# Attention blocks: weight casts behind the heads, keys first, queries in two halves, norm squares ahead of row copies

### Which function is being tuned?

```python
# router of the experts, 4 groups x 8 experts
p_grp = softmax(h @ w_rg + b_rg); le = h @ w_re + b_re          # 1024 x 4, 1024 x 32

# attention block 0: 8 heads, two 64-wide score maps per head
h = rmsnorm_2(x, norm1_g[0]) * (1.0 + scale1) + shift1
q, k, v = split(h @ a_w_qkv, 3)                                  # 1024 x 3072; rope on 16 of 64 features
o = softmax(q1 @ k1.T) @ v - lam * softmax(q2 @ k2.T) @ v        # per head
o = rmsnorm_2(o, subln_g) * (1.0 - lam_init)                     # per head
x = x + gate1 * (o @ a_w_o)                                      # 1024 x 1024
h = rmsnorm_2(x, norm2_g[0]) * (1.0 + scale2) + shift2
x = x + gate2 * swiglu(h, f_w_in[0], f_w_out[0])                 # D_FF = 2816

# attention block 1: 8 query heads of 128 features, 2 key heads, 2 value heads
q, k, v = split(h @ b_w_qkv, ...)                                # 1024 x (1024 + 256 + 256)
q = axial_rope(rmsnorm_2(q, qnorm_g)); k = axial_rope(rmsnorm_2(k, knorm_g))   # per head of 128
o = softmax(q @ k.T * 128 ** -0.5) @ v
x = x + gate1 * (o @ b_w_o)                                      # then norm and swiglu, as above
```

### What does the change do?

- `load` of `b_w_qkv`: keys and values (columns 1024 to 1535) first, then the queries' two halves; the order of the outputs, copies and casts goes with it.
- Block 1, keys: row sums of squares on VectorE as before; inverse root, the two multiplications and rope on GpSimd.
- Block 1, queries: copied, squared, normed and rotated in two halves of four heads. The roots are a `Sqrt` on ScalarE and a reciprocal on VectorE, here and for block 0's output norm (both were `pow` on GpSimd).
- First cast and subtraction of `a_o` and `b_o`: inside the loop over the heads, at heads 4 and 5.
- Squares for the norm behind the output projection: ahead of the copy of the turned `ada` rows on ScalarE; the turn of row group 8 moves to the end of block 1's heads.
- The router's weights and biases are asked for before GpSimd waits for the merged mixer; the last scatter of the experts signals each PSUM bank by itself, and VectorE's sums wait bank by bank.

```diff
@@ block.sync
-                g = plan["b_qkv"] + j
-                load(slot(g, KC, 512), kxn(a["b_w_qkv_2"][0])[:, :, j * 512:(j + 1) * 512], g)
+                g, c0 = plan["b_qkv"] + j, (j + 2) % 3 * 512
+                load(slot(g, KC, 512), kxn(a["b_w_qkv_2"][0])[:, :, c0:c0 + 512], g)
@@ block.gpsimd: the four loads of the router, moved up to here
             root(mst[:, 24:32], mst[:, 8:16], mst[:, 16:24], P, LN_EPS, hm_rstd)
+            pool.dma_start(wr[:, :, 0:NG], a["w_rg"][0].rearrange("(c p) n -> p c n", p=P)).then_inc(wr_in, 16)
...
             pool.wait_ge(merged, 1)
@@
             store_rows(6)
             load_bias(7)
-            pool.wait_ge(o_var, 1)
-            root(hst[:, 32:48], hst[:, 0:16], hst[:, 16:32], P, RMS_EPS, o_rstd)
@@
             pool.wait_ge(o_var, 2)
-            root(hst[:, 40:56], hst[:, 0:16], hst[:, 20:36], P, RMS_EPS, o_rstd)
-            pool.wait_ge(o_var, 3)
-            root(hst[:, 56:60], hst[:, 16:20], hst[:, 36:40], P, RMS_EPS, o_rstd)
+            root(hst[:, 56:60], hst[:, 48:52], hst[:, 52:56], P, RMS_EPS, k_rstd)
...
+            step(pool.tensor_tensor(kv_, kv_, hst[:, 56:60]..., ALU.mult))
+            step(pool.tensor_tensor(kv_, kv_, qkg[:, 1:2, :]..., ALU.mult))
+            for a_ in range(2):
...
+                for w, (x_, y_) in enumerate(((x1, cos), (x2, sin), (x2, cos), (x1, sin))):
+                    step(pool.tensor_tensor(t4[w], x_, y_, ALU.mult))
+                step(pool.tensor_tensor(x1, t4[0], t4[1], ALU.subtract))
+                ins = pool.tensor_tensor(x2, t4[2], t4[3], ALU.add)
@@ block.tensor
-                scatter(False, True, 1, 1).then_inc(moe_full, 1)
+                for t in range(TT):
+                    for n in range(2):
+                        last = pe.matmul(acc[2 * t + n][:, :], pw[:, 1, n, t * P:(t + 1) * P], ysb[:, n, :], start=False, stop=True)
...
-            turned()
             norm_feature(3, x)
@@
-            pe.wait_ge(rope_done, 3)
-            for t in range(TT):
-                for u in range(2):
+            pe.wait_ge(k_ready, 1)
+            fill([(ksb[:, t, kv * P:(kv + 1) * P], kv * S + t * P) for t in range(TT) for kv in range(B_KV)])
+            for u in range(2):
+                pe.wait_ge(rope_done, 3 + u)
+                for t in range(TT):
                     fill([(qsb[:, t, (4 * u + c) * P:(4 * u + c + 1) * P], c * P) for c in range(4)])
-            pe.wait_ge(rope_done, 4)
-            fill([(ksb[:, t, kv * P:(kv + 1) * P], kv * S + t * P) for t in range(TT) for kv in range(B_KV)])
@@
-            heads(B_HEADS, A_HEADS, b_scores, b_weights, b_values)
+            heads(B_HEADS, A_HEADS, b_scores, b_weights, b_values, lambda: turn_rows(8))
             out_turn()
-            pe.wait_ge(row_done, 9)
             project_split("b_o", ...)
-            turn_rows(8)
-            turned()
@@ block.scalar, block 0
             to_feature_major(kT)
-            cast("a_o", 0)
             rows_turned(6)
@@ loop over the heads
                 weights_turned(hd)
+                if hd == 4:
+                    cast("a_o", 0)
+            act.activation(warm, eps6, ACT.Sqrt)
             act.wait_ge(pv_read, A_HEADS)
             act.activation(ksb[:, :, :], osb[:, :, :], ACT.Square).then_inc(o_sq, 1)
             cast("a_o", 1)
+            act.wait_ge(o_var, 1)
+            act.activation(hst[:, 16:32], hst[:, 0:16], ACT.Sqrt, bias=eps6, scale=1.0 / P).then_inc(o_rstd, 1)
@@ swiglu
-                rows_turned(7 + l)
                 half_squares(4 + 2 * l, BY_HALF)
+                if l == 0:
+                    rows_turned(7)
@@ block 1
+            for u in range(2):
+                if u == 0:
+                    casts_for("b_qkv", 1, 3)
+                for t in range(TT):
+                    take("bq", 2 * u + t, qsb[:, t, u * 512:(u + 1) * 512], whole)
+                act.activation(q_squares[u], qsb[:, :, u * 512:(u + 1) * 512], ACT.Square).then_inc(o_sq, 1)
+                act.wait_ge(o_var, 3 + u)
+                act.activation(hst[:, 16 + 8 * u:24 + 8 * u], hst[:, 8 * u:8 + 8 * u], ACT.Sqrt, bias=eps6, scale=1.0 / P)\
+                   .then_inc(o_rstd, 1)
...
-            cast("b_o", 0)
@@ loop over the heads
                 weights_turned(hd)
+                if hd == 4:
+                    cast("b_o", 0)
+            rows_turned(8)
@@ block.vector
+                            dve.wait_ge(moe_full, max(2 * t + n, 1))
...
-            subtract("a_o", 0)
...
+                if hd == 5:
+                    subtract("a_o", 0)
...
+            now(dve.reciprocal(hst[:, 32:48], hst[:, 16:32]))
@@ block 1
+            for u in range(2):
+                dve.wait_ge(o_sq, 3 + u)
+                dve.tensor_reduce(hst[:, 8 * u:8 * u + 8]..., q_squares[u]..., AX.X, ALU.add).then_inc(o_var, 1)
+                dve.wait_ge(o_rstd, 2 + u)
+                now(dve.reciprocal(hst[:, 32 + 8 * u:40 + 8 * u], hst[:, 16 + 8 * u:24 + 8 * u]))
+                now(dve.tensor_tensor(v, v, ..., ALU.mult))
+                now(dve.tensor_tensor(v, v, ..., ALU.mult))
...
+                    rotate(v[:, :, :, a_, 0, :], v[:, :, :, a_, 1, :], *cs, t4, rope_done if a_ else None)
@@
-            subtract("b_o", 0)
             add_rows(8)
@@ loop over the heads
+                if hd == 5:
+                    subtract("b_o", 0)
```

More of the change, by code:

```diff
@@ L92, in gemm_plan @@
     out += [("ao", j, "dve") for j in range(4)]
-    out += [("bq", j, "act") for j in range(4)] + [("bkv", j, "act") for j in range(2)]
+    out += [("bkv", j, "act") for j in range(2)] + [("bq", j, "act") for j in range(4)]
     out += [("bo", j, "dve") for j in range(4)]
@@ L269, in build @@
         qsb, osb, qT = gv[:, 0:2, :], h, hT
+        q_squares = (ksb[:, :, 512:1024], phase[:, 6144:7168].rearrange("p (t n) -> p t n", t=TT))
         ysum = phase[:, 5120:5120 + TT * D].rearrange("p (t n) -> p t n", t=TT)
@@ L354, in build @@
         f_full, fs_done, f_done, facc_full = (sem(n) for n in ("f_full", "fs_done", "f_done", "facc_full"))
+        k_rstd, k_ready = sem("k_rstd"), sem("k_ready")
         out_done = sem("out_done")
@@ L373, in wait_chunk @@
             eng.wait_ge({"act": ht_act, "dve": ht_dve}[who], n)
-        turned_rows = {0: 2, 1: 4, 2: 5, 3: 6, 4: 7, 5: 9, 6: 24, 7: 37, 8: 55}
+        turned_rows = {0: 2, 1: 4, 2: 5, 3: 6, 4: 7, 5: 9, 6: 24, 7: 37, 8: 51}
         ROWS_AFTER = {2: 1, 5: 2, 6: 3, 7: 4}
@@ L758, in _ @@
             root(mst[:, 24:32], mst[:, 8:16], mst[:, 16:24], P, LN_EPS, hm_rstd)
+            pool.dma_start(wr[:, :, 0:NG], a["w_rg"][0].rearrange("(c p) n -> p c n", p=P)).then_inc(wr_in, 16)
+            pool.dma_start(wr[:, :, NG:36], a["w_re"][0].rearrange("(c p) n -> p c n", p=P)).then_inc(wr_in, 16)
+            pool.dma_start(rbias[:, 0:NG], a["b_rg"].broadcast_to([P, NG])).then_inc(wr_in, 16)
+            pool.dma_start(rbias[:, NG:36], a["b_re"].broadcast_to([P, NE])).then_inc(wr_in, 16)
             pool.wait_ge(merged, 1)
@@ L771, in _ @@
             pool.memset(xg[:, :, 2 * S:XS], 0.0).then_inc(iota_ready, 1)
[L772 to L775, removed]
             load_mod(1, 2)
@@ L838, in _ @@
             pool.wait_ge(o_var, 2)
-            root(hst[:, 40:56], hst[:, 0:16], hst[:, 20:36], P, RMS_EPS, o_rstd)
-            pool.wait_ge(o_var, 3)
-            root(hst[:, 56:60], hst[:, 16:20], hst[:, 36:40], P, RMS_EPS, o_rstd)
+            root(hst[:, 56:60], hst[:, 48:52], hst[:, 52:56], P, RMS_EPS, k_rstd)
+            pool.wait_ge(k_rstd, 1)
+            pool.wait_ge(att_in, 16 * 10)
+            read(pool, "bkv", 1)
+            kv_ = ksb[:, :, 0:2 * P].rearrange("p t (m n) -> p t m n", n=P)
+            step(pool.tensor_tensor(kv_, kv_, hst[:, 56:60].rearrange("p (t m) -> p t m", t=TT).unsqueeze(3)
+                                    .to_broadcast([P, TT, B_KV, P]), ALU.mult))
+            settle()
+            step(pool.tensor_tensor(kv_, kv_, qkg[:, 1:2, :].unsqueeze(1).to_broadcast([P, TT, B_KV, P]), ALU.mult))
+            settle()
+            kr = ksb[:, :, 0:2 * P].rearrange("p t (m a b n) -> p t m a b n", a=2, b=2, n=32)
+            kscr = kT[:, :, :].rearrange("p c n -> p (c n)")
+            for a_ in range(2):
+                cos, sin = (r_[:, :, 32 * a_:32 * a_ + 32].unsqueeze(2).to_broadcast([P, TT, B_KV, 32]) for r_ in (ropec, ropes))
+                x1, x2 = kr[:, :, :, a_, 0, :], kr[:, :, :, a_, 1, :]
+                t4 = [kscr[:, 512 * (a_ + 1) + P * w:512 * (a_ + 1) + P * (w + 1)].rearrange("p (t m n) -> p t m n", t=TT, m=B_KV)
+                      for w in range(4)]
+                for w, (x_, y_) in enumerate(((x1, cos), (x2, sin), (x2, cos), (x1, sin))):
+                    step(pool.tensor_tensor(t4[w], x_, y_, ALU.mult))
+                settle()
+                step(pool.tensor_tensor(x1, t4[0], t4[1], ALU.subtract))
+                ins = pool.tensor_tensor(x2, t4[2], t4[3], ALU.add)
+                if a_:
+                    ins.then_inc(k_ready, 1)
```

(80 more changed lines are left out.)

### What does the profiler show before the change?

One profiled execution on the slowest core, in us unless ns is written; L12 is line 12 of the kernel. 1 busy time (PEld: TensorE's weight loads), 2 busy tenths in 40 slices (PEclk: granted clock), 3 DMA queues, 4 the chain that ended last, 5 costly groups with the idle time before them and its releaser, 6 DMA issues.

```text
span 1542.1 us, 19435 instructions
## 1 busy us (share of the span) xinstructions
PE 1359.9 (88%) x7975; PEld 939.8 (61%) x7975; DVE 601.5 (39%) x1017; ACT 392.5 (25%) x584; POOL 161.4 (10%) x202
## 2 busy tenths in 40 slices
PE   4989998859998898899885995889999987899997
PEld 1764354346544444444443773579999756799997
DVE  1138533251111111111114535655555664555555
ACT  1101031112000000000003434443333435433333
POOL 2000100013122113113211000000000010000000
PEclk8999999969999999999998997999999997899999
DMA  8998982325999999999999354535455563135530
GB/s 344 395 382 340 406 319 110 123 87 196 427 423 427 425 429 425 424 429 425 427 423 365 145 218 183 193 107 179 164 196 211 199 235 134 60 132 195 207 116 27
DMA packets 110679, 410.66 MB, mean 266 GB/s; under 512 B 5768, under 2 KB 50953, under 8 KB 85022
## 3 DMA queue, kind: packets, MB, share of 16 engines
q1 hardware_dynamic: 108046, 403.87, 67.0%
q0 software_dynamic: 2288, 4.93, 1.1%
q10 hardware_dynamic: 288, 1.05, 0.2%
HBM read 408.72 MB, written 1.12 MB: 266 GB/s over the span
## 4 chain that ended last, share of the span: by engine, by line
PE 62%; DMA 24%; DVE 8%; ACT 4%; issue 1%; POOL 1%; SPq 0%; DVEq 0%; ACTq 0%
DMA ring<-in_w_e_up 21%; PE bank L1398 15%; PE bank L1001 9%; PE bank L954 8%; PE bank L1439 7%; PE bank L1195 6%; PE bank L992 4%; PE bank L906 3%; PE bank L1207 2%; PE bank L1229 2%; DMA ring<-in_w_ada 1%; DMA ring<-in_a_w_o 1%; PE bank L1181 1%; PE bank L932 1%; ACT hT L1553 1%
## 5 line engine op out<-in xcount | busy, mean ns | idle before, releaser
L1195 PE MATMUL bank<-ring,hT 128*64 128x256 f32 x2048 | 233.2, 384 | 26.3 <-DMA ring<-in_w_e_up 14.1
L1195 PEld LDWEIGHTS bank<-ring,hT 128*64 128x64 f32 x2048 | 145.9, 137 | 103.9 <-DMA ring<-in_w_e_up 23.5
L1398 PE MATMUL bank<-h_high,w_high_part 128*128 128x256 f32 x640 | 181.2, 283 | 1.5 <-DVE ring_low L2458 1.5
L1398 PE MATMUL bank<-h_high,ring_low 128*128 128x256 f32 x640 | 181.1, 283 | 0.0
L1398 PE MATMUL bank<-h_low,w_high_part 128*128 128x256 f32 x640 | 181.1, 283 | 0.0
L2458 DVE TENSOR_TENSOR ring_low<-ring,w_high_part 128x2048 fp32r<-128x2048 f32 x66 | 150.9, 2292 | 76.5 <-ACT w_high_part L1804 75.4
L1229 PE MATMUL bank<-ring,phase 128*64 128x512 f32 x512 | 119.2, 603 | 21.4 <-DMA ring<-in_w_e_down 16.6
L1804 ACT CAST w_high_part<-ring 128x2048 fp32r<-128x2048 f32 x64 | 121.5, 1904 | 59.1 <-PE bank L1439 59.1
L1398 PEld LDWEIGHTS bank<-h_high,w_high_part 128*128 128x128 f32 x640 | 122.8, 192 | 2.6 <-DVE ring_low L2458 1.9
L1398 PEld LDWEIGHTS bank<-h_low,w_high_part 128*128 128x128 f32 x640 | 122.8, 192 | 0.7
L1398 PEld LDWEIGHTS bank<-h_high,ring_low 128*128 128x128 f32 x640 | 122.8, 192 | 0.0
(11 more groups left out here) (389 smaller groups left out, 1845.6 us busy)
## 6 DMA issues: line engine op xcount, KB each, us to landing
ring<-in_w_e_gate SPq DMA_DIRECT2D x32, 2048.0 KB, 24.2
ring<-in_w_e_up SPq DMA_DIRECT2D x32, 2048.0 KB, 23.3
ring<-in_w_e_down SPq DMA_DIRECT2D x32, 2048.0 KB, 23.2
ring<-in_ada_w SPq DMA_DIRECT2D x24, 2048.0 KB, 10.5
ring<-in_f_w_in SPq DMA_DIRECT2D x44, 1024.0 KB, 7.5
ring<-in_w_ada SPq DMA_DIRECT2D x12, 2048.0 KB, 15.4
ring<-in_f_w_out SPq DMA_DIRECT2D x22, 1024.0 KB, 5.5
ring<-in_w_in SPq DMA_DIRECT2D x10, 2048.0 KB, 15.4
```

What stands on the lines that cost most here:

```text
L1195: last = pe.matmul(sc[0][64 * n:64 * n + 64, m * 256:(m + 1) * 256], xw[:, b % 2, k, :], s[:, k, n * 256:(n + 1) * 256], start=(k == 0), s ...
L1398: last = pe.matmul(sc[m][:, u * S:(u + 1) * S], w[z][:, k, u, :], (hhi, hlo)[y][:, k, :], start=(k == 0 and z == y), stop=(k == KC - 1 and ...
```

### How fast was the old version?

| | |
|---|---|
| time, median of 3 runs | 1544.5 us (1541.45 to 1544.75) |
| the profiled execution's own time | 1543.89 us |
| span of the profiled execution | 1542.1 us |
| granted TensorE clock, mean | 0.957 |
| busy: PE, DVE, ACT, POOL | 88%, 39%, 25%, 10% |
| chain that ended last: PE, DMA, DVE, ACT, POOL | 62%, 24%, 8%, 4%, 1% |
| expert weights on that chain (`ring<-in_w_e_up`) | 21% |
| ScalarE table load between the output projection and the next norm, on the chain (block 0, block 1) | 1.28 us, 1.28 us |
| GpSimd product, 128x512 (mean of 32) | 1273 ns |

### Faster or slower?

The kernel now needs 2.6% less time.

The changed kernel takes 1502.1 us (median of 4 runs, 1501.32 to 1508.12) against 1544.4 us; the ratio to the kernel before is 0.9742, 95% interval 0.9717 to 0.9767. The profiled execution of the changed kernel was its slowest, 1508.12 us with a span of 1506.2 us, so the two traces differ by 35.9 us where the medians differ by 42.3. Of the missing 6.4 us, 3.9 are a late start ahead of the router: this execution came to the mixer's last residual product at 311.0 us, the kernel before at 307.1, and the six kernels of the experiments at 306.9 to 309.6.

A forecast was written before the change was run, and what follows sets the result against it. The prediction held both attention blocks bound by order, not work, with TensorE waiting for the first head. Block 0's 16.5, block 1's 17.5, the router's 3.5 and the experts' 1 made 38.5 us, so 1506 us, range 1495 to 1522.

The forecast's parts named there:

- Block 0's heads sooner by 14.7 us: Block 0: without the cast ahead of the heads, the first maximum comes near 929, not 943.68: 14.7 us less.
- The 3 us to be given back in the loop: Block 0's loop over the heads, paced by VectorE: the moved cast and subtraction come back there, about 3 us.
- The root off GpSimd, 2.5 us: Block 0's output norm: GpSimd's root of 2.94 us becomes two short instructions, 2.5 us less.
- Squares ahead of the row copy, 2.5 us for each block: Both attention blocks: squares ahead of the row copy save 2.5 us each; block 0's term includes the table load leaving the chain.
- Block 1's first exponential sooner by 17.5 us: Block 1's start: with the queries in halves, the first exponential comes near 1264, not 1281.72: 17.5 us less.
- The 5 us from there to the first exponential: Block 1, behind the second half of the queries: turning, scores and maximum take some 5 us.
- 2.5 us given back in block 1's loop: Block 1's loop over the heads: the moved cast and subtraction give back 2.5 us.
- Keys hidden on GpSimd: Block 1: the keys' 12 smaller and 2 larger products on GpSimd should end near 1250, hidden.
- Router, 3.5 us: Router: features ready some 4 us sooner without the wait for the biases' load, expert weights' stream moving along: 3.5 us less.
- The experts' end by bank, 1 us: End of the experts: handling it bank by bank takes 1 us less.
- The strongest way to the other side: Attention blocks: GpSimd's slow strided key products slow VectorE, and casts stall heads; ends near 1550 us; chance of slower 0.02.
- casts inside the loops that wait for their weights: Loops over the heads: the moved casts wait for weights and stall every head, part of the slower case near 1550 us.

### Why was the prediction right, and where its steps missed?

The prediction was 1506 us, in a range of 1495 to 1522; measured were 1502.1. The direction and the size came out. One step was wrong by 7.4 us, and that the sum still came within 4 us is in part luck: the two traces differ by 35.9 us, and 6.5 of these are TensorE's granted clock in four places (1.8 and 1.6 us in the output projections, 0.8 and 2.3 in the products of the norms behind them), which the prediction did not have at all. For block 0 its own terms add up to 16.7 us (14.7 less 3, and twice 2.5), where it wrote 16.5; measured in the traces were 19.6.

**Main cause.** In the attention blocks TensorE waited for work that stood behind other work in the engines' streams. The largest single piece, with 14.4 us at the first head, is block 0's cast of the output projection's weight: ScalarE stood idle 12.41 us for its load, ahead of heads whose data were ready. Putting back only that cast and its subtraction made the kernel 10.2 us slower, 1512.3 us. The next is block 1's first head. The keys' work on VectorE, 7.7 us that stood behind the queries', now lies ahead of it, and the queries are ready no later for that, because they are normed in two halves, the first while TensorE still projects: with the halves joined the kernel took 1512.8 us, and the first exponential came 7.2 us later. The third is that the squares of the norm no longer stand behind the copy of the turned ada rows: with the copies put back it took 1510.3 us.

**Block 0's heads sooner by 14.7 us: held.** The first row maximum came 14.4 us sooner (112.7 to 98.2). The 3 us to be given back in the loop measured 3.7 us; the subtraction of 2.20 us stands on the chain there.

**The root off GpSimd, 2.5 us: mechanism right, too small.** GpSimd's 2.94 us became a square root of 0.31 us on ScalarE and a reciprocal of 0.26 on VectorE. The stretch from the last head to the output projection fell by 3.4 us, and the projection itself by 1.8 us, for a reason that the prediction did not have: the granted clock. With the root alone back on GpSimd, TensorE was idle 2.91 us ahead of the turning of the heads' outputs, its clock stood at 0.51 in the projection's first 4.3 us, and the projection took 23.2 us in place of 21.2. The times of that kernel do not part it from the changed one, so this cost stands on the traces. The Trainium skill, "TensorE: Matmul & The Clock Gate", Part 1, says that the clock has a state of 1.2 GHz after idleness and one of 2.4 GHz under load; the trace agrees on the two levels, with 0.51 and 1.00 over the same products.

**Squares ahead of the row copy, 2.5 us for each block: mechanism right, mis-sized.** Block 0 gained 4.0 us (12.5 to 8.5) and block 1 gained 5.6 us (12.4 to 6.8). Of these, 3.2 us in each block are the order's: from VectorE's last products on the projection to TensorE's first product for the norm it took 6.4 us before and takes 3.2 now. Before the change the table load of 1.28 us and all four squares stood behind the projection; now only two squares do. The rest, 0.8 and 2.3 us, is the granted clock in the 32 products behind that point: 0.57 and 0.58 before, 0.68 and 1.00 after. With the copies put back, block 1's stretch was 12.7 us again, at a clock of 0.55 in those products, and the kernel took 1510.3 us. The Trainium skill, "ScalarE: Activation LUTs", What ACT_TABLE_LOAD costs, gives about 1283 ns for such a load; the trace has 1.28 us.

**Block 1's first exponential sooner by 17.5 us: this step failed.** It came 10.1 us sooner (71.9 to 61.8). The prediction took the copy at 1244.64 for the projection's last, and so had the first half's 6.9 us run at 1243 to 1250 and the second half end near 1259. But that copy was the queries' last: the keys and values were projected behind it, another 48 products of about 0.23 us, and the last copy stands at 1255.52. These 11 us had already hidden the queries' copy, squares, sums and root. With the keys first they lie ahead of the queries. Counted from the start of block 1's sums (1209.83 before, 1190.83 after), the second half's work ended at 1247.5, which is 1266.5 in the times of the kernel before: 7.5 us behind the 1259 of the prediction. The 5 us from there to the first exponential came out (5.1). The end of the whole projection was the right place to count from: before, it was 26.2 us ahead of the first exponential, after, 15.5 us.

So the queries were ready 56.7 us behind those sums in both traces: no sooner than before. What fell away is what stood between them and the first exponential, 15.1 us before and 5.1 after. 7.7 us of this are the keys' sums, root, norm and rope (1266.6 to 1274.3). The rest is, by an estimate from the two traces, the moved cast and subtraction: from TensorE's first score product to VectorE's first maximum it took 4.6 us before (1276.10 to 1280.69), with the subtraction of 2.29 us and an addition of 0.68 just ahead of the maximum, and 2.1 us after (1249.61 to 1251.72). Neither was run alone. The halves were: with them joined, 7.2 of the 10.1 us are gone, so the keys' new place pays little without them.

**2.5 us given back in block 1's loop: did not show.** The loop took 22.4 and 22.5 us. The subtraction of 2.20 us is on the chain. Against it, the clock stood at 0.50 for 6.8 us behind the first exponential before (to 1288.5) and for 2.5 us after (to 1255.1), and then went to 1.00. That the two cancel is an argument from the two traces; they were not run apart. This, the squares and 1.6 us in block 1's output projection, the last of them wholly and the squares in part the clock's, make up for the missing 7.4 us: block 1 gained 16.9 us in all, where 17.5 stood.

**Keys hidden on GpSimd: right, and not needed.** They were ready 13 us ahead of the queries. With the keys on VectorE the kernel took 1505.3 us, not parted from the change by the intervals, and the first exponential came 0.5 us sooner. They had to stand ahead of the queries for that, which no run takes back.

**Router, 3.5 us: held by the trace.** TensorE started on the router 3.6 us sooner behind the mixer's last residual product (12.3 to 8.7). With the loads put back late the kernel took 1506.8 us, a ratio of 0.9747 that its interval does not part from the changed kernel's 0.9742, but in its trace the experts' sums began 522.8 us behind that product, where six traces with the early loads have 516.4 to 520.5.

**The experts' end by bank, 1 us: held, outside the two traces compared.** Before, VectorE's sums began when all eight products of the last scatter were done, 3.7 us behind the first (827.20 to 830.94). In the six kernels of the experiments, all of which keep the signal by bank, they began 2.3 us behind it, with the products as fast as before: 1.4 us sooner. So it is in the trace of the kernel with block 0's casts put back:

```profile
824.81 3.70 PE L1282 MATMUL bank<-hT,phase 128*128 128x512 f32 x8 [1.48 <-DVE hT L2332]
...
827.10 0.69 DVE L2185 TENSOR_TENSOR part<-bank,mod 128x512 f32<-128x512 f32 x1
```

The changed kernel's own trace hides this: there the same products ran at a clock of 0.50 for the first 3.9 us and took 5.78 us, and the sums began 3.89 us behind the first. The signal was not put back alone.

The six kernels took 10.2, 10.7, 3.2, 8.1, 4.5 and 4.7 us more by the medians, 41.4 together, next to a gain of 42.3. That closeness is not evidence: by the ratios, each against its own runs of the kernel before, the same six come to 29 us, three of them (the root, the router's loads, the keys on VectorE) are not parted from the changed kernel by their intervals, and the one with the keys on VectorE still has them ahead of the queries.

The strongest way to the other side, GpSimd's strided products slow and slowing VectorE, did take place on a small scale: a product of 128x512 took 3.38 us beside VectorE's subtraction, after one of 1.04 us without it, and VectorE's first half took 7.9 us against 6.9. It cost nothing at the first head, since both had slack: the keys were ready 13 us early, and VectorE waited 1.04 us for the second half's squares. The other half of it, casts inside the loops that wait for their weights, did not take place: the casts in both loops started without an idle time of ScalarE ahead of them.

### What carries over to other kernels?

An instruction that waits for a load does not belong ahead of work whose data are there, on any in-order engine: look in the timeline for an idle time that ended with a DMA, and ask what stood behind it. When work is laid beside another stage, count from the end of that whole stage, for every output that it makes, and not from the last row that a chain of waits happens to show. An engine that idles while another one produces can take its input in parts; which engine takes the smaller piece did not matter here, once it stood ahead of the larger one.

### What did the runs show of the hardware?

A gap of 2.91 us in TensorE's work ahead of block 0's output projection went with a clock of 0.51 in the 4.3 us that followed, one of 0.21 us with 1.00. The projection took 1.8 to 2.0 us more for it, on top of the gap. In block 1 the same stretch ahead of the projection, 4.7 us long with TensorE busy 2.26 of its last 4.3 us in both traces, was followed by 0.60 before and by 1.00 after. Windows of the kernel before:

```profile
1304.60:1308.90 4.30, 2.26 (x17) 1.72 (x17) 1.33 (x4) 4.03 (x6) 0.00 (x0) 1.00 0.00 0
1308.90:1313.20 4.30, 4.30 (x12) 3.39 (x13) 4.30 (x6) 1.73 (x1) 0.00 (x0) 0.60 0.00 0
```

And of the changed kernel:

```profile
1275.60:1279.90 4.30, 2.26 (x17) 1.72 (x17) 1.49 (x5) 4.04 (x7) 0.00 (x0) 1.00 0.00 0
1279.90:1284.20 4.30, 4.30 (x19) 3.55 (x20) 4.30 (x6) 1.75 (x1) 0.00 (x0) 1.00 0.00 0
```

Block 1's projection took 21.2 us in all seven traces of changed kernels and 22.8 in the one before. The 4.3 us ahead of it do not explain it, and it stays open.

The norm behind the output projections takes 6.8 or 8.4 us in kernels that do not differ there. TensorE's first 20 products of it took 2.51 us in block 1 of the changed kernel, at a clock of 1.00, 4.14 in block 0, where 998.6 to 1003.8 has a clock of 0.67, and 4.62 in block 1 of the kernel before. The chain of waits of the kernel before, and of the changed one:

```profile
1338.07 4.62 PE bank L932 x20
```

```profile
1304.28 2.51 PE bank L955 x20
```

A difference of 1.6 us between two single traces is therefore no evidence of a change.

VectorE and GpSimd slow each other: a multiplication of 128x1024 on VectorE took 1.47 us beside GpSimd's products and 1.22 us without, products of 128x256 up to 0.68 and 0.42 us, and four of GpSimd's 128x128 products took 3.68 us in place of 1.73. GpSimd's product of 3.38 us started 0.06 us behind VectorE's subtraction of 2.29 us and took 2.34 us longer than the 1.04 us of the one ahead of it, about as long as if it had waited for the subtraction to end. The Trainium skill, "GPSIMD Engine Reference", 1. Specifications, names SBUF interfaces that GpSimd shares with VectorE, with contention where VectorE reads two inputs from SBUF; these products do, and the trace agrees. With the keys on VectorE each such product of the first half took 1.22 and 0.42 us again.
